# Scan stage: one PSUM tensor per direction with merged masks and copies, and another order at the end of TensorE's step

## The chip, the cores and the metric

One core of one Trainium2 chip runs the whole program. The metric is device time in microseconds (us) of one execution, the median of three runs. A profiled execution stands beside them, and every duration below comes from it.

## The reference

The reference is two blocks over 1024 tokens of width 1024. The first has a mixer (a short convolution beside a recurrence over 8 heads of width 64, run in both directions) and a convolutional feed-forward; the second is attention and pooling. The change touches only the recurrence, which carries a state S of 64 x 64 per head through 256 context tokens and then 1024 tokens:

```python
def step(S, inp):
    r_t, w_t, kk_t, b_t, v_t, k_t = inp
    sa = jnp.einsum("bhvk,bhk->bhv", S, kk_t)
    S = (S * w_t[:, :, None, :] - sa[..., None] * b_t[:, :, None, :]
         + v_t[..., None] * k_t[:, :, None, :])
    return S, jnp.einsum("bhvk,bhk->bhv", S, r_t)
```

It runs forward and in reverse, and the two results y are added.

## The kernel before

The recurrence is computed in chunks of 64 tokens: 20 steps s = 0 to 19, the first 4 over the context (no output y there), the other 16 over the sequence. Both directions x = 0 and x = 1 go through every step side by side. Within a chunk the recurrence becomes matrix products and the inverse of a triangular 64 x 64 matrix per head. The inverse is made in batches of 4 steps: TensorE makes raw products (`blocks`, L1197, in two halves), ScalarE copies them to SBUF (`raw`), SyncE's queue stores them to DRAM (`store_raw`, L1098) and loads them back in another layout (`load_blocks`), VectorE inverts 32 x 32 blocks (`blocks`, L1478, a quarter in each step), and SyncE's queue stores and reloads the result. TensorE and ScalarE then finish the inverse of the chunk u = s + 1 within step s: `level_y` (L1228) makes the last level's first product, ScalarE copies it to `yd`, `last_u` (L1240) makes the second, ScalarE copies it to `ud` (semaphore `u`).

Each direction has four PSUM banks: bank 0 and bank 1 hold the triangular products of the two heads (and bank 0 the transposes of `token_major` and the result of `level_y`), bank 2 holds g, then the state's update in its first half, and z of one head, then y, in its second half. Bank 3 is shared by z of the other head, by `last_u` and by `blocks`.

Every engine has its order of work written out by hand, one loop over s per engine, with semaphores between them. TensorE's step s before the change is: `chain_g_values` (L1249), `token_major` for u (the transposes, L1211), `chain_g_state` (L1261), `triangles` for direction 0 (L1220), `chain_z` (L1272), `triangles` for direction 1, `chain_s` for both (L1283), `blocks` if the step is in `pres`, `level_y`, `chain_y` (L1290; only with s >= 4), a wait for `raw` if the step is in `pres`, `last_u`. `pres` holds four steps: s = 2, 3, 6 and 7 make raw products 6, 7, 8 and 9 (2 to 5 are made ahead of the loop). ScalarE has one copy or pair of copies for each of these parts, in the order in which TensorE makes them; all of its copies have line L1348. VectorE masks the triangular products into `lm` (L1435, one instruction per head and direction), adds the state (`chain_s`, L1441 and L1443), adds y from s = 12 on (L1422; before that ScalarE copies y), and does its quarter of the inverse.

`chain_g_values` of a step waits for `lm`, for the state `s1`, and for `yo`, the reading of the y of the step before, since y lies in the same bank. `chain_y` waits for `s1` of both directions.

The queue of SyncE runs in order as well. Its step s first loads the operands `op` (512 KB) and `vz` (128 KB) of both directions for chunk s + 2 (L1078, L1079; ring of three, so it waits until the step s - 1 is done with them); the step after an odd `pres` also issues `load_blocks`. At its end it does, for a step in `pres`, `store_raw` with 8 DMAs if the number of the raw product is odd (s = 3 and s = 7; it waits for `raw`), and `load_pre` (which waits for `blocks`). So the loads for chunk s + 3 stand behind the store of step s in this queue. `token_major` for chunk u waits for the loads of u.

Of the kernel before, what the change touches and what calls it, by code (L numbers as in the profile page):

```python
# [21 lines left out]
P = 128  # L22
# [10 lines left out]
C = 64  # L33
# [974 lines left out]
def scan(nc, d, t):  # L1008
# [9 lines left out]
    with ExitStack() as st:  # L1018
# [27 lines left out]
        wi = sb("wi", [P, HB // 2 * HB // 2])  # L1046
        bank = [[st.enter_context(nc.psum_tensor(f"c_ps{x}{n}", [P, BANK], F32)) for n in range(4)] for x in DIRS]
        S = lambda name, x: sem(f"{name}{x}")
        half = lambda ap, w=0: ap[:, PAIRS * C * w:PAIRS * C * (w + 1)].rearrange("p (q c) -> p q c", q=PAIRS)
        quad = lambda ap: ap[:].rearrange("p (q w c) -> p q w c", q=PAIRS, w=2)  # L1050
        first = lambda ap: ap[:, 0:PAIRS * HB].rearrange("p (q c) -> p q c", q=PAIRS)
        z_out = lambda x, h: half(bank[x][2 + h], 1)
        slot_of = lambda x, s: (s, SLOTS - 1 - s)[x]
        place = lambda x, u: u // 2 % 2 * 2 + (u % 2, 1 - u % 2)[x]
# [137 lines left out]
        def _(pe):  # L1192
# [18 lines left out]
            def token_major(x, u):  # L1211
                wait(f"loaded{u % 3}_", x, (u // 3 + 1) * 32)
                wait("lm", x, 2 * u)
                wait("yd", x, u)
                out = bank[x][0][:].rearrange("p (q c) -> p q c", q=PAIRS)
                for q in range(PAIRS):
                    mm = nc.tensor.transpose(out[:, q], op_ring[x][u % 3][:, q, PAIR_BK[x]], t["c_ident"])
                mm.then_inc(S("p_bk", x), 1)
# [9 lines left out]
            def level_y(x, u):  # L1228

                wait("lm", x, 2 * u + 2)  # L1230
                wait(f"inv{u // BATCH % 2}_", x, 96 * (u // BATCH // 2 + 1))
# [17 lines left out]
            def chain_g_values(s):  # L1249
                for x in DIRS:  # L1250
                    wait("lm", x, 2 * s + 2)
                    wait("s1", x, s)
                    wait("yo", x, s - NCTX)
# [63 lines left out]
            for s in range(STEPS):  # L1317
                u, more = s + 1, s + 1 < STEPS
                chain_g_values(s)
                if more:  # L1320
                    both_dirs(token_major, u)
                chain_g_state(s)
                if more:
                    triangles(0, u)
                chain_z(s)
                if more:
                    triangles(1, u)
                both_dirs(chain_s, s)
                if s in pres:
                    blocks(pres[s])  # L1330
                if more:
                    both_dirs(level_y, u)
                if has_y(s):
                    chain_y(s)
                if s in pres:
                    for x in DIRS:
                        wait("raw", x, pres[s] - 1)
                if more:
                    both_dirs(last_u, u)

        @block.scalar
        def _(act):
# [33 lines left out]
            def chain_z(x, s):  # L1376
                wait("p_z", x, s + 1)
                for h in HEADS:
                    a = copy(vz[x][s % 3][OF_B[x], h], z_out(x, h)[OF_B[x]], -1.0)
                a.then_inc(S("zc", x), 1)  # L1380

# [13 lines left out]
            for s in range(STEPS):  # L1395
# [3 lines left out]
                both_dirs(chain_g, s)  # L1399
                both_dirs(chain_z, s)  # L1400
                if s in pres:
                    both_dirs(blocks, pres[s])
                if more:
                    both_dirs(level_y, u)
                if NCTX <= s < MET:
                    both_dirs(chain_y, s)
                if more:
                    both_dirs(last_u, u)

        @block.vector  # L1410
        def _(dve):
# [20 lines left out]
            def triangles(x, u):  # L1432
                wait("p_lm", x, u + 1)
                for h in HEADS:
                    TT(lm[x][u % 2][:, h], quad(bank[x][h]), bc(t["c_tri"][:, x], 1, PAIRS), ALU.mult).then_inc(S("lm", x), 1)  # L1435

# [2212 lines left out]
```

## Time and profile before

| what | value |
|---|---|
| median of 3 runs | 2303.59 us (2299.06 to 2304.72) |
| profiled execution, its own time | 2301.86 us |
| its span, first to last instruction | 2300.0 us |
| TensorE busy | 2083.9 us (91%) |
| VectorE busy | 1521.8 us (66%) |
| ScalarE busy | 873.9 us (38%) |
| first matmul of step 0 to last of step 19 | about 535 us to 785 us of the span |

Start times below are us from the start of the span. TensorE's matmul rows carry a line, the tile they write and read, and how many stand in the row; what stands in square brackets is the idle time before the row and what ended it. Consecutive matmuls overlap, so the next row's start, not the row's own end, says how long a group holds the engine.

### The profile page before, as it was taken

The numbers are of one execution on the slowest core, as the hardware profiler recorded it, in microseconds if no ns is written. First come the engines' busy times: TensorE is split into PE (matmuls) and PEld (weight loads), VectorE is DVE, ScalarE is ACT, GpSimd is POOL, SyncE is SP. The second block draws the span as 40 slices with busy tenths as digits, with TensorE's granted clock in tenths as the row PEclk, the third lists the DMA queues.
The fourth block names the chain that finished last, engine by engine and source line by source line (L and its number), as shares of the span: only waits on it lengthen the run. The fifth ranks groups of instructions, "written<-read, shape, count | busy, mean of one in ns | idle before, by whom it ended". The sixth has DMA issues, their size and how long they took to land. (4 is left out here: it accounts for less than half of the span.)

```text
span 2300.0 us, 36974 instructions
## 1 busy us (share of the span) xinstructions
PE 2083.9 (91%) x15096; PEld 1604.1 (70%) x15096; DVE 1521.8 (66%) x2035; ACT 873.9 (38%) x1411; POOL 776.8 (34%) x456
## 2 busy tenths in 40 slices
PE   7779999946878899899999989999899999999898
PEld 2656777735767677688877767887677777776566
DVE  5887767779785446898888891246636665545644
ACT  3434444413444356533333332353524443333320
POOL 0424334400021042777777743434222101111111
PEclk9889999977898899999999999999999999999899
DMA  7463343478765422122212255433212111102512
GB/s 285 173 217 114 106 144 112 133 208 207 199 191 149 149 82 92 46 83 83 83 70 78 83 209 198 147 107 117 76 65 74 56 43 50 65 19 76 186 60 83
DMA packets 181336, 271.16 MB, mean 118 GB/s; under 512 B 74281, under 2 KB 122025, under 8 KB 176817
## 3 DMA queue, kind: packets, MB, share of 16 engines
q1 hardware_dynamic: 176560, 252.02, 33.8%
q10 hardware_dynamic: 4608, 16.78, 2.0%
q8 instruction: 121, 1.98, 0.4%
q14 instruction: 47, 0.38, 0.1%
HBM read 200.53 MB, written 68.23 MB: 117 GB/s over the span
## 5 line engine op out<-in xcount | busy, mean ns | idle before, releaser
L105 PE MATMUL b_ps<-h_hi,b_wpool 128*128 128x512 f32 (+1 forms) x976 | 301.7, 387 | 17.5 <-DVE h_lo L920 7.0
L2956 PE MATMUL g_ps<-g_h_hi,w 128*128 128x512 f32 x784 | 258.1, 401 | 4.9 <-ACT g_q L3149 4.9
L3269 POOL TENSOR_TENSOR w<-raw_down,w 128x1024 fp32r<-128x1024 f32 x38 | 94.1, 2476 | 460.6 <-ACT w L3127 460.6
L105 PEld LDWEIGHTS b_ps<-h_hi,b_wpool 128*128 128x128 f32 x976 | 182.9, 193 | 66.0 <-issue 18.7
L2225 DVE SCALAR_TENSOR_TENSOR e_vars<-grid,vec,e_vars 128x1024 f32<-128x1024 f32 x168 | 216.1, 1286 | 7.5 <-ACT e_vars L1972 4.2
L105 PE MATMUL b_ps<-h_lo,b_wpool 128*128 128x512 f32 (+1 forms) x488 | 184.9, 379 | 0.0
L2956 PEld LDWEIGHTS g_ps<-g_h_hi,w 128*128 128x128 f32 x784 | 147.7, 188 | 39.0 <-ACT g_q L3149 5.6
L2956 PE MATMUL g_ps<-g_h_lo,w 128*128 128x512 f32 x392 | 154.6, 394 | 0.0
L2637 POOL TENSOR_TENSOR g_down_lo<-raw_down,g_down_hi 128x1408 fp32r<-128x1408 f32 x26 | 86.6, 3335 | 141.2 <-ACT g_down_hi L2537 141.2
L2476 PE MATMUL g_pb<-g_z_hi,g_down_hi 128*128 128x512 f32 x286 | 114.6, 401 | 14.7 <-DVE g_down_lo L2714 9.8
L715 POOL TENSOR_TENSOR b_wpool<-raw_in,b_wpool 128x1024 fp32r<-128x1024 f32 x26 | 67.0, 2578 | 173.5 <-ACT b_wpool L513 173.5
L2476 PE MATMUL g_pb<-g_z_hi,g_down_lo 128*128 128x512 f32 x286 | 113.2, 396 | 0.0
L2476 PE MATMUL g_pb<-g_z_lo,g_down_hi 128*128 128x512 f32 x286 | 112.5, 393 | 0.0
L1952 ACT ACTIVATE e_main_hi<-e_raw_up 128x512 fp32r<-128x512 f32 x68 | 41.9, 622 | 172.5 <-DMA e_raw_up<-w_ffn 170.2
L105 PEld LDWEIGHTS b_ps<-h_lo,b_wpool 128*128 128x128 f32 x488 | 94.3, 193 | 17.4 <-issue 2.0
L2066 POOL TENSOR_TENSOR e_main_lo<-e_raw_up,e_main_hi 128x512 fp32r<-128x512 f32 x68 | 92.5, 1364 | 15.6 <-ACT e_main_hi L1952 15.6
L3417 DVE COPY g_pt<-g_pb 128x512 f32<-128x512 f32 (+2 forms) x144 | 74.2, 552 | 19.5 <-PE g_pb L3015 18.3
L3049 PE MATMUL g_ps<-g_h_hi,w 128*128 128x512 f32 x224 | 77.4, 416 | 9.9 <-DVE g_sq L3425 3.3
L2956 PEld LDWEIGHTS g_ps<-g_h_lo,w 128*128 128x128 f32 x392 | 74.0, 189 | 16.2 <-issue 0.7
L1435 DVE TENSOR_TENSOR c_lm<-c_ps,con_mixer 128x512 f32<-128x512 f32 x80 | 51.2, 685 | 47.4 <-PE c_ps L1224 47.1
L3447 DVE SCALAR_TENSOR_TENSOR raw_down<-g_ps,g_gs 128x128 f32<-128x128 f32 x32 | 9.3, 292 | 107.8 <-PE g_ps L3031 107.8
L2274 DVE TENSOR_TENSOR e_z<-e_act_g,combine 128x512 f32<-128x512 f32 x42 | 63.4, 1549 | 22.7 <-ACT e_act_g L1985 22.7
(511 smaller groups left out, 5313.6 us busy)
## 6 DMA issues: line engine op xcount, KB each, us to landing
e_raw_up<-w_ffn SPq DMA_DIRECT2D x22, 1024.0 KB, 4.9
raw_down<-w_down SPq DMA_DIRECT2D x32, 704.0 KB, 4.2
c_op<-ops SPq DMA_DIRECT2D x40, 512.0 KB, 5.0
raw_down<-w SPq DMA_DIRECT2D x38, 512.0 KB, 3.7
b_xin<-ada_rows ACTq DMA_DIRECT2D x32, 512.0 KB, 5.1
raw_in<-w SPq DMA_DIRECT2D x26, 512.0 KB, 4.2
zs<-e_z SPq DMA_DIRECT2D x21, 512.0 KB, 2.6
ops<-b_xin SPq DMA_DIRECT2D x20, 512.0 KB, 5.1
```

The costliest lines, as they stand in the source:

```text
L105: last = nc.tensor.matmul(out, w[:, k, :], x[:, k, cols], start=(k == 0 and n == 0), stop=(k == nk - 1 and n == 2))
L715: TT(weights(s)[1], raw, weights(s)[0].bitcast(F32), ALU.subtract).then_inc(sem("lo"), 1)
L1435: TT(lm[x][u % 2][:, h], quad(bank[x][h]), bc(t["c_tri"][:, x], 1, PAIRS), ALU.mult).then_inc(S("lm", x), 1)
L2066: TT(w_lo[slot], a_of[slot] if i < PLAIN else source[slot], w_hi[slot].bitcast(F32), ALU.subtract).then_inc(sem(f"w_lo{slot}"), 1)
L2225: STT(out=acc, in0=view, scalar=wt, in1=acc, op0=ALU.mult, op1=ALU.add).then_inc(sem("conv"), 1)
L2274: a = TT(z[:, cols(g)], act_g[:, cols(g)], val_of(g, i), ALU.mult)
L2476: mm = nc.tensor.matmul(bank_of(g, j), w[s][:, k], y[:, f], start=(f == 0 and i == 0), stop=(f == NFF - 1 and i == 2))
L2637: nc.gpsimd.tensor_tensor(w_lo[w_slot(n)], raw[:, n % 2], w_hi[w_slot(n)].bitcast(F32), ALU.subtract).then_inc(sem(f"w_lo{n % 2}"), 1)
L2956: mm = nc.tensor.matmul(out_bank, ww[w % 2][:, k], xx[g][:, k], start=(k == 0 and a == 0), stop=(k == KD - 1 and a == 2))
L3049: mm = nc.tensor.matmul(ps[1][:], ww[w % 2][:, k], xx[g][:, k], start=(a == 0 and b == 0), stop=(a == 1 + LAST and b == 2))
L3269: nc.gpsimd.tensor_tensor(w_lo[w % 2], raw[:, w % 2], w_hi[w % 2].bitcast(F32), ALU.subtract).then_inc(sem("lo"), 1)
L3417: nc.vector.tensor_copy(pt[:, h, at // P:to // P].rearrange("p b c -> p (b c)"), turned[u % 2][:, 0:to - at]).then_inc(sem("unturned"), 1)
```

## The change

Three things change, in the scan alone.

The four PSUM banks of a direction become one tensor of 4 banks; `bank[x][n]` is now a slice of it, at the same place. VectorE's mask of the two heads (two instructions of 128 x 512 per direction) becomes one of 128 x 1024 over banks 0 and 1, and `lm` counts one per chunk instead of two. ScalarE's copy of z (two of 64 x 256 per direction) becomes one of 64 x 512 that reads the second halves of banks 2 and 3.

The end of TensorE's step becomes `chain_s`, `level_y`, `last_u`, `chain_y`, and then `blocks` if the step is in `pres`. `blocks` now waits for `u` of this chunk, since `last_u` wrote bank 3 just before. The wait for `raw` moves into the next step, ahead of `chain_z`. ScalarE's order follows: `level_y`, `last_u`, `chain_y`, `blocks`. The order of SyncE's queue and of VectorE stays.

```diff
-        bank = [[st.enter_context(nc.psum_tensor(f"c_ps{x}{n}", [P, BANK], F32)) for n in range(4)] for x in DIRS]
+        banks = [st.enter_context(nc.psum_tensor(f"c_ps{x}", [P, 4 * BANK], F32)) for x in DIRS]
+        bank = [[banks[x][:, BANK * n:BANK * (n + 1)] for n in range(4)] for x in DIRS]
+        z_both = lambda x: banks[x][:, 2 * BANK:4 * BANK].rearrange("p (h w z) -> p h w z", h=2, w=2)[:, :, 1]
...
@@ TensorE: token_major, level_y, chain_g_values
-                wait("lm", x, 2 * u)
+                wait("lm", x, u)
-                wait("lm", x, 2 * u + 2)
+                wait("lm", x, u + 1)
-                    wait("lm", x, 2 * s + 2)
+                    wait("lm", x, s + 1)
...
@@ TensorE: the step
                 chain_g_state(s)
                 if more:
                     triangles(0, u)
+                if s - 1 in pres:
+                    for x in DIRS:
+                        wait("raw", x, pres[s - 1] - 1)
                 chain_z(s)
                 if more:
                     triangles(1, u)
                 both_dirs(chain_s, s)
-                if s in pres:
-                    blocks(pres[s])
                 if more:
                     both_dirs(level_y, u)
+                    both_dirs(last_u, u)
                 if has_y(s):
                     chain_y(s)
                 if s in pres:
                     for x in DIRS:
-                        wait("raw", x, pres[s] - 1)
-                if more:
-                    both_dirs(last_u, u)
+                        wait("u", x, u + 1)
+                    blocks(pres[s])
...
@@ ScalarE
-                for h in HEADS:
-                    a = copy(vz[x][s % 3][OF_B[x], h], z_out(x, h)[OF_B[x]], -1.0)
-                a.then_inc(S("zc", x), 1)
+                copy(vz[x][s % 3][OF_B[x]].rearrange("p h q c -> p h (q c)"), z_both(x)[OF_B[x]], -1.0).then_inc(S("zc", x), 1)
...
                 both_dirs(chain_z, s)
+                if more:
+                    both_dirs(level_y, u)
+                    both_dirs(last_u, u)
+                if NCTX <= s < MET:
+                    both_dirs(chain_y, s)
                 if s in pres:
                     both_dirs(blocks, pres[s])
-                if more:
-                    both_dirs(level_y, u)
-                if NCTX <= s < MET:
-                    both_dirs(chain_y, s)
-                if more:
-                    both_dirs(last_u, u)
...
@@ VectorE: triangles
-                for h in HEADS:
-                    TT(lm[x][u % 2][:, h], quad(bank[x][h]), bc(t["c_tri"][:, x], 1, PAIRS), ALU.mult).then_inc(S("lm", x), 1)
+                TT(lm[x][u % 2][:].rearrange("p h q w c -> p (h q) (w c)"), banks[x][:, 0:2 * BANK].rearrange("p (n z) -> p n z", z=2 * C),
+                   bc(t["c_tri"][:, x].rearrange("p w c -> p (w c)"), 1, 2 * PAIRS), ALU.mult).then_inc(S("lm", x), 1)
```

## Rows read from the trace of the kernel before

**Rows 1.** Waits in the scan, 535 to 786: total us, times, longest

```profile
PE c_ps L1297 <- DVE c_s L1441: 10.2, 13, 1.1
...
PE c_ps L1287 <- ACT c_vz L1348: 0.7, 1, 0.7
```

**Rows 2.** Timeline of TensorE, end of step 12: start, us, line, tiles

```profile
698.96 0.82 PE L1235 MATMUL c_ps<-c_td,c_lm 32*32 32x32 f32 x32
700.55 0.69 PE L1297 MATMUL c_ps<-c_op,c_sc 64*64 64x64 f32 x32 [0.77 <-DVE c_s L1441]
701.18 1.15 PE L1302 MATMUL c_ps<-c_lm,c_vz 128*64 128x64 f32 x32
702.26 0.60 PE L1245 MATMUL c_ps<-c_ud,c_yd 32*32 32x32 f32 x32
702.95 0.69 PE L1256 MATMUL c_ps<-c_vz,c_lm 64*64 64x64 f32 x32
```

**Rows 3.** Timeline of VectorE and ScalarE, end of step 12

```profile
698.00 1.29 DVE L1435 TENSOR_TENSOR c_lm<-c_ps,con_mixer 128x512 f32<-128x512 f32 x2 [0.36 <-PE c_ps L1224]
...
699.45 0.66 ACT L1348 ACTIVATE c_yd<-c_ps 128x128 f32<-128x128 f32 x2 [1.22 <-PE c_ps L1235]
...
699.99 0.41 DVE L1441 TENSOR_TENSOR c_s<-c_sc,c_ps 128x256 f32<-128x256 f32 x1
...
701.91 0.89 DVE L1422 TENSOR_TENSOR c_y<-c_y,c_ps 128x256 f32<-128x256 f32 x2 [1.04 <-PE c_ps L1302]
...
702.75 1.12 ACT L1348 ACTIVATE c_ud<-c_ps 32x128 f32<-32x128 f32 x4 [2.64 <-PE c_ps L1245]
```

**Rows 4.** Groups of instructions by shape, whole program: count, busy us, mean ns, idle

```profile
L2154 DVE TENSOR_TENSOR c_y<-c_y,e_gates 128x1024 f32<-128x1024 f32 x4 | 4.9, 1220 | 1.7 <-PE e_gates L1726 1.7
```

**Rows 5.** Timeline of TensorE, steps 2 to 5: the rows that blocks and loads touch

```profile
572.02 0.44 PE L1235 MATMUL c_ps<-c_td,c_lm 32*32 32x32 f32 x16 [0.76 <-DVE c_lm L1435]
...
575.36 1.12 PE L1217 MATMUL c_ps<-con,c_op 128*128 128x128 f32 x4 [0.84 <-DMA c_vz<-vts]
...
582.16 0.92 PE L1206 MATMUL c_ps<-c_pre 64*64 64x64 f32 x45
...
586.24 1.13 PE L1256 MATMUL c_ps<-c_vz,c_lm 64*64 64x64 f32 x32
...
602.28 1.12 PE L1217 MATMUL c_ps<-con,c_op 128*128 128x128 f32 x4 [0.25 <-DMA c_vz<-vts]
```

**Rows 6.** Timeline of TensorE, steps 7 and 9

```profile
633.73 1.16 PE L1206 MATMUL c_ps<-c_pre 64*64 64x64 f32 x64
634.83 0.60 PE L1235 MATMUL c_ps<-c_td,c_lm 32*32 32x32 f32 x32
...
651.33 1.09 PE L1217 MATMUL c_ps<-con,c_op 128*128 128x128 f32 x8
```

**Rows 7.** Timeline of SyncE's queue: first store of raw, last load of chunks 6, 10

```profile
584.69 6.10 SPq L1104 DMA_DIRECT2D pb<-c_raw  x8
...
594.39 0.58 SPq L1079 DMA_DIRECT2D c_vz<-vts  x1
...
635.57 6.43 SPq L1104 DMA_DIRECT2D pb<-c_raw  x8
...
643.84 0.59 SPq L1079 DMA_DIRECT2D c_vz<-vts  x1
```

**Rows 8.** DMA issues of 594.3 to 594.8: KB, us from issue to landing

```profile
c_vz<-vts SPq DMA_DIRECT2D x1, 128.0 KB, 7.8
```

**Rows 9.** DMA issues of 643.8 to 644.3

```profile
c_vz<-vts SPq DMA_DIRECT2D x1, 128.0 KB, 7.0
```

**Rows 10.** Stretch 712.6 to 719.4: us, TensorE busy (instructions), granted clock, DMA

```profile
712.60:719.40 6.80, 6.77 (x156) 0.55 0.63 98
```

**Rows 11.** Timeline of TensorE ahead of that stretch and in it

```profile
709.66 0.37 PE L1224 MATMUL c_ps<-c_op 64*128 64x128 f32 x1 [1.57 <-issue]
...
713.69 1.97 PE L1302 MATMUL c_ps<-c_lm,c_vz 128*64 128x64 f32 x32
```

## The prediction

> **What bounds the kernel now.** I read the page first: TensorE is busy 91% of the span and every other engine less, and the scan lies between 535 and 785 us. Then the waits of that stretch, to see which of TensorE's idle times the change can touch. The largest that repeats stands ahead of `chain_y`: 13 of the 16 steps that have a y wait there for VectorE's state, 10.2 us together [rows 1]. Then the timeline of one step. The reader is to see one chain in it [rows 2, 3]: the masks of direction 1 start at 698.00 and end at 699.29; behind them in VectorE's order come both directions' state updates, and the second add ends at 699.99 + 0.41 = 700.40. `chain_y` starts at 700.55, after 0.77 us of idle TensorE. Then 1.71 us of `chain_y` (700.55 to 702.26), 0.60 us of `last_u`, and the next step at 702.95. Last I read SyncE's queue, since a moved step moves its DMAs: TensorE waits for loads of `vz` at the transposes of step 3 (0.84 us) and of step 5 (0.25 us) [rows 5], so these loads have no slack at all.
>
> **The merged instructions.** A pair of masks takes 1.29 us from its start to its end [rows 3]. One VectorE instruction of 128 x 1024 that reads two PSUM banks takes 1.22 us elsewhere in this program [rows 4]. So a mask is done 0.07 us earlier. Bounds: nothing, if the broadcast over eight groups costs the 0.07; and 0.14, the whole fixed cost of an instruction (an estimate from 0.41 us for 256 elements [rows 3] and 1.22 for 1024: 1.05 ns per element and 0.14 us beside them), if the pair overlapped nowhere. I take 0.07, the difference of the two rows. It lies on the chain masks, state, `chain_y`.
>
> The Trainium skill, in "VectorE: DVE Perf Modes", section "The TRN2 errata", gives an fp32 `tensor_tensor` of N elements (N + 151) / 0.96 ns, so that one instruction fewer would save 157 ns. By that sum each of the 13 waits would lose 0.16 instead of 0.07 us, 1.2 us more in all, if nothing else ended them; the rows show a pair in 1.29 and not in 1.38 us.
>
> The merged copy of z has no row like it. A pair of ScalarE's smaller copies takes 0.66 us [rows 3], so it saves between nothing and 0.33 per direction; nearest is VectorE's 0.07 for a merge of two. But it is covered: TensorE does `triangles` of direction 1 between `chain_z` and `chain_s`, and `chain_s` waited for z just once, 0.7 us [rows 1], in step 19, which has no `triangles`. There it gives about 0.1 us. Without the cover it would give the same in every step. The cover stays.
>
> **last_u moved ahead of chain_y, an ordinary step.** Where it goes there are 0.77 us of idle. It needs `yd`, which ScalarE copies from 699.45 to 700.11 [rows 3], direction 1 last, and the 0.07 us of the mask doesn't help, since the first copy holds up the second. Then about 0.13 us for the semaphore (700.40 to 700.55 is 0.15 for one) and half of `last_u`, 0.27: it ends at about 700.51. `chain_y` could start at 700.55 - 0.07 = 700.48. So it starts at 700.51 instead of 700.55: `last_u` fits into the old wait almost exactly.
>
> Behind `chain_y`, though, `last_u` was the cover for reading y. The two adds of y run from 701.91 to 702.80, 0.54 us beyond the end of `chain_y` at 702.26 [rows 2, 3]; ScalarE's copies in steps 4 to 11 are about as long. `chain_g_values` waits for `yo` of both directions, and now nothing lies between. It starts at 702.22 + 0.54 + 0.13 = 702.89, before 702.95. The wait has only changed its place. Gain 0.06 us per step, 13 steps: -0.8 us. If both semaphore delays are 0.05 instead of 0.13 it is 0.14 per step, -1.8; if the state's wait would have been absorbed elsewhere, up to +0.5 us (the 0.54 of the reading) in each of the few steps where TensorE's own issue gap stood ahead of `chain_y`.
>
> **blocks at the end of the step, TensorE.** Steps 6 and 7 have no wait ahead of `chain_y` now, because `blocks` (633.73 to 634.83) hides the state. After `chain_s` they take 1.10 + 0.54 (`level_y`, 0.60 less what the next group overlaps, as in 1.16 and 1.10) [rows 6] + 1.71 + 0.60 = 3.95 us. In the new order: 1.55 (from 698.96 to 700.51 as above) + 1.71 + 1.10 = 4.36, with y's reading behind `blocks`. +0.4 us each, +0.8.
>
> In steps 2 and 3 there is no y. `blocks` waits for `u`: ScalarE needs 1.12 us for the four `ud` copies [rows 3], half of which starts when the first `last_u` ends. From the end of `chain_s`: `last_u` of direction 0 ends at 1.23, the copies run from 1.35 to 2.47, `blocks` from 2.53 to 3.63. Step 3 took 586.24 - 582.16 = 4.08 us, a matmul short of 64 in its first row, so with an issue gap in it [rows 5]: -0.45 if the gap goes away, 0 if not. Step 2 is held by late masks (572.02) [rows 5], then `yd`, `last_u`, `ud` and `blocks` follow in a row to about 574.7, and the transposes of direction 1, which now start at 575.36 behind a load, start at about 575.85: +0.5. Together 0 to +0.5.
>
> **blocks at the end of the step, SyncE's queue.** This is the largest term. `store_raw` in steps 3 and 7 waits for `raw`, and behind it stand 8 stores (6.1 and 6.4 us of issue) and then the loads of chunks 6 and 10 [rows 7].
> Step 3: `blocks` now ends at 582.16 + 0.5 (the shift from step 2) + 3.63 = 586.3; with 0.7 for the raw copy of direction 0 (as from 634.83 to 635.57) the store moves from 584.69 to about 587.0, by 2.3 us. The last load of chunk 6 was issued at 594.39 and landed 7.8 us later, at 602.2 [rows 8], and the transposes waited for it until 602.28 [rows 5]. All of the 2.3 us come through: the scan is then 2.3 us late, whatever it had gained before.
> Step 7: `blocks` ended 1.10 after `chain_s`, now 4.36 after it; the store moves by 3.2 us against `chain_s`, of which the longer step takes up 0.4. The last load of chunk 10 landed at 643.84 + 7.0 = 650.84 [rows 9]; the transposes of direction 1 began halfway through the row of 651.33, at 651.85 [rows 6]: 1.0 us of slack. Stall 3.2 - 0.4 - 1.0 = 1.8 us.
> Bounds of the two: nothing for both, if the DMA engines and not the issue set the landing; 2.3 and 2.8 if the gaps and landings fall badly. I take 2.3 and 1.8, because one is a chain that is already tight. The load of chunk 12 in step 11 is held by the inverse and not by this; it gives back about 0.6 us, the wait that stood there and is now absorbed.
>
> **Sum.** Late load in step 5, with steps 0 to 3 in it: +2.3. Steps 6 and 7: +0.8. Late load in step 9: +1.8. Step 11: -0.6. The ordinary steps -0.8, the last step's z -0.1. Total +3.4 us. The profiled execution took 2301.86 us (span 2300.0), which gives 2305.3; its own time lies 1.7 us below the median of the runs, so the forecast for the median is 2303.6 + 3.4 = 2307. What a measurement here can tell from no change is 0.3%, 6.9 us.
>
> **Rivals.**
> *B, the loads land in time.* Landing took 7.8 us at one place and 7.0 at the other [rows 8, 9], so it isn't a constant, and a later issue may find the DMA engines freer. Then both stalls go, and steps 0 to 7 leave 0 to +1.3: with -0.9 for the rest the time is 2303 to 2304. Against it: the transposes of step 5 waited on just this load.
> *C, faster.* The new wait for y stays hidden, and `last_u` is simply gone from the path: 13 x 0.60 = -7.8 us, 2296. It decides if reading y ends within 0.1 us of `chain_y`, or TensorE's issue gaps (the one of 1.57 us is one [rows 11]) fall just there, and the clock stays up. Against it: 702.80 is 0.54 us after 702.26.
> *D, slower, by the clock.* Between 712.6 and 719.4 the granted clock was 0.55, close to the lower of its two levels, 1.2 GHz, after an idle of 1.57 us ahead of 709.66; the second half of `chain_y` took 1.97 us there against 1.15 [rows 2, 10, 11], 0.82 us lost in 1.9. So 3.4 us at the low level cost about 1.4. The two stalls of about 2 us and the new 0.65 ahead of each step's start come with no work beside them. From three more such pieces on: 3.4 + 3 x 1.4 = +7.6 us, 2311; with six, 2315.
> The Trainium skill, in "TensorE: Matmul & The Clock Gate", section "HAM oscillation", says that a wait for DMA between groups of matmuls can throttle the array again so that the next group starts cold. By that the two late loads are the place where D would begin.
> *E, that the change doesn't do what it says,* is excluded in one part only: the matmuls are the same in number, so no work leaves TensorE.
>
> **How the numbers follow.** The forecast 0.38 and B 0.10 end within 0.3%: 0.48. C 0.22 is faster, D 0.30 slower (the clock's pattern in the scan is uneven, so both are large). The likeliest case's own range is 2303 to 2310. For eight in ten the range goes from C's 2296 to just beyond D with six pieces, 2316.
>
> **What would show each step.** Right: the wait ahead of L1297 gone or below 0.1 us in ordinary steps, and a new one of 0.6 to 0.7 ahead of L1256 that ends with L1422 or ScalarE's copy of y; masks at 1.2 us each; stores of raw near 587 and near 641; waits for `vz` at L1217 of about 2.5 us in step 5 and 1.8 in step 9. Wrong: no wait at L1217 there (B), no wait ahead of L1256 (C), or a mean clock over the scan clearly above or below the one before with other terms as I have them (C or D). What I can't read from this trace is where TensorE's issue gaps fall after the change; they would move the sum most.

## The result, and the profile of the changed kernel

The changed kernel takes 2309.79 us (median of 7 runs, 2305.26 to 2316.88) against 2301.70 for the kernel before on the same chip (7 runs, 2292.83 to 2306.13). The ratio is 1.0042, 95% interval 1.0025 to 1.0059: slower by 9.7 us, somewhere between 5.8 and 13.6. That lies within the range of 2296 to 2316, and 3 us above the forecast of 2307, but the forecast gave +3.4 us, a result "within 0.3%", as the likeliest. The change costs about three times that, and falls just on the side of the slower cases. That the time itself came so near is in part luck: the forecast started from 2303.59 us, the median of three runs of the kernel before, and its seven runs here have 2301.70. One run of `e13_u_ahead_again` below took 2645 us at a granted clock of 0.737 instead of 0.95, which its ratio below leaves out and its median does not.

Where it shows first is the end of step 12, the same step as in [rows 2] and [rows 3]. TensorE's timeline of the changed kernel (start us, length us, line, what is computed, idle time ahead of it):

```profile
709.98 0.76 PE L1237 MATMUL c_ps<-c_td,c_lm 32*32 32x32 f32 x32
710.79 0.76 PE L1247 MATMUL c_ps<-c_ud,c_yd 32*32 32x32 f32 x32
711.50 0.69 PE L1299 MATMUL c_ps<-c_op,c_sc 64*64 64x64 f32 x32
712.12 1.15 PE L1304 MATMUL c_ps<-c_lm,c_vz 128*64 128x64 f32 x32
713.89 0.75 PE L1258 MATMUL c_ps<-c_vz,c_lm 64*64 64x64 f32 x32 [0.61 <-DVE c_y L1422]
```

The lines have moved by two: `level_y` is L1237, `last_u` L1247, `chain_y` L1299 and L1304, `chain_g_values` L1258. Compare with [rows 2]: the 0.77 us ahead of `chain_y` are gone, `last_u` stands in them, and 0.61 us have appeared ahead of `chain_g_values`, waiting for VectorE's add of y. From the start of `level_y` to that of `chain_y` it was 700.55 - 698.96 = 1.59 us and is 1.52; from `level_y` to the next `chain_g_values` it was 3.99 and is 3.91.

VectorE in the same step, which answers to [rows 3]:

```profile
709.01 1.23 DVE L1434 TENSOR_TENSOR c_lm<-c_ps,con_mixer 128x1024 f32<-128x1024 f32 x1 [0.42 <-PE c_ps L1226]
...
712.86 0.89 DVE L1422 TENSOR_TENSOR c_y<-c_y,c_ps 128x256 f32<-128x256 f32 x2 [1.04 <-PE c_ps L1304]
```

And the waits of the scan, 535 to 792, which answer to [rows 1] (total us, times, longest):

```profile
PE c_ps L1219 <- DMA c_vz<-vts: 5.9, 4, 3.4
...
PE c_ps L1258 <- DVE c_y L1422: 4.3, 7, 0.6
...
PE c_ps L1258 <- ACT c_y L1351: 3.4, 6, 0.6
...
PE c_ps L1208 <- ACT c_ud L1351: 1.6, 2, 0.9
...
PE c_ps L1289 <- ACT c_vz L1351: 0.7, 1, 0.7
...
PE c_ps L1299 <- DVE c_s L1441: 0.6, 1, 0.6
```

13 waits of 10.2 us ahead of `chain_y` have become one of 0.6; in their place 13 waits for y, 4.3 + 3.4 = 7.7 us, stand ahead of the next step. The row that matters is the one for the loads: 5.9 us in four waits, 1.7 in three before. The wait for z in the last step is 0.7 us as it was.

The groups by shape in the same stretch show the merged instructions (times, then busy us and mean ns of one):

```profile
L1434 DVE TENSOR_TENSOR c_lm<-c_ps,con_mixer 128x1024 f32<-128x1024 f32 x38 | 46.2, 1224 | 59.0 <-PE c_ps L1226 58.9
...
L1351 ACT ACTIVATE c_vz<-c_ps 64x512 f32<-64x512 f32 x40 | 23.7, 593 | 29.7 <-PE c_ps L1280 29.2
```

Now the loads. SyncE's queue of the changed kernel, which answers to [rows 7]:

```profile
592.07 4.82 SPq L1106 DMA_DIRECT2D pb<-c_raw  x8
...
600.52 0.59 SPq L1081 DMA_DIRECT2D c_vz<-vts  x1
...
646.87 6.38 SPq L1106 DMA_DIRECT2D pb<-c_raw  x8
...
655.09 0.58 SPq L1081 DMA_DIRECT2D c_vz<-vts  x1
```

The scan of this execution began at 538.18 and that of the kernel before at 535.19 (the first `chain_g_values`), so 3.0 us are to be taken off when the two are compared. The stores of raw come 4.4 us later in step 3 (592.07 against 584.69) and 8.3 later in step 7 (646.87 against 635.57), the last loads behind them 3.1 and 8.3. They landed 7.7 and 7.2 us after their issue, where [rows 8] and [rows 9] have 7.8 and 7.0:

```profile
c_vz<-vts SPq DMA_DIRECT2D x1, 128.0 KB, 7.7
...
c_vz<-vts SPq DMA_DIRECT2D x1, 128.0 KB, 7.2
```

So of these two loads the landing has hardly changed, only the issue. TensorE in steps 3, 5, 7 and 9, which answers to [rows 5] and [rows 6]:

```profile
584.51 0.76 PE L1237 MATMUL c_ps<-c_td,c_lm 32*32 32x32 f32 x32
585.33 0.40 PE L1247 MATMUL c_ps<-c_ud,c_yd 32*32 32x32 f32 x13
587.85 0.65 PE L1247 MATMUL c_ps<-c_ud,c_yd 32*32 32x32 f32 x19 [2.12 <-issue]
589.42 1.98 PE L1208 MATMUL c_ps<-c_pre 64*64 64x64 f32 x64 [0.93 <-ACT c_ud L1351]
...
606.07 1.11 PE L1219 MATMUL c_ps<-con,c_op 128*128 128x128 f32 x4 [0.67 <-DMA c_vz<-vts]
608.24 1.11 PE L1219 MATMUL c_ps<-con,c_op 128*128 128x128 f32 x4 [1.06 <-DMA c_vz<-vts]
...
640.94 0.86 PE L1237 MATMUL c_ps<-c_td,c_lm 32*32 32x32 f32 x32
...
645.74 0.46 PE L1208 MATMUL c_ps<-c_pre 64*64 64x64 f32 x16 [0.55 <-issue]
...
660.44 1.12 PE L1219 MATMUL c_ps<-con,c_op 128*128 128x128 f32 x4 [3.43 <-DMA c_vz<-vts]
662.31 1.12 PE L1219 MATMUL c_ps<-con,c_op 128*128 128x128 f32 x4 [0.75 <-DMA c_vz<-vts]
```

What to see: the transposes of step 9, which ran all eight at once in [rows 6], wait 3.43 + 0.75 us. And each four of them take 1.11 or 1.12 us, as long as all eight did there: they start at the low clock. Four stretches behind that stall (length, TensorE busy with the number of instructions, granted clock, DMA share, GB/s), in the changed kernel:

```profile
657.00:660.40 3.40, 0.01 (x2) 0.75 1.00 279
660.40:664.00 3.60, 2.81 (x32) 0.50 1.04 344
664.00:668.00 4.00, 4.00 (x92) 0.81 0.88 335
668.00:672.00 4.00, 3.72 (x152) 1.00 0.49 86
```

0.50 is the 1.2 GHz level and 1.00 the 2.4 GHz one. So the first stretch behind the wait was run at the low level, and a part of the next: the transposes cost 1.12 + 1.12 = 2.24 instead of 1.09 us, and the two groups behind them 1 us more than at full clock (`chain_g_state` 1.13 against 0.69, the first `triangles` 1.67 against 1.16). That is 2 us that no row of waits shows, on top of the 4.2 waited.

### The profile page after: what moved, and what is told of

Same layout as the page of the kernel before. It is cut to its first block and busy times, and to the rows that moved or that the text cites. A ratio compares the mean times of both kernels' runs of the same rounds, so it can differ in the third digit from the quotient of the medians.

```text
span 2308.0 us, 36898 instructions
## 1 busy us (share of the span) xinstructions
PE 2090.3 (91%) x15096; PEld 1610.0 (70%) x15096; DVE 1517.8 (66%) x1995; ACT 872.4 (38%) x1371; POOL 775.4 (34%) x456
## 3 DMA queue, kind: packets, MB, share of 16 engines
q8 instruction: 121, 1.98, 0.4%
## 5 line engine op out<-in xcount | busy, mean ns | idle before, releaser
L1434 DVE TENSOR_TENSOR c_lm<-c_ps,con_mixer 128x1024 f32<-128x1024 f32 x40 | 48.5, 1223 | 59.0 <-PE c_ps L1226 58.9
L2956 PEld LDWEIGHTS g_ps<-g_h_lo,w 128*128 128x128 f32 x392 | 73.9, 189 | 16.2 <-issue 0.7
```

Of the source, the lines that this page charges most:

```text
L1434: TT(lm[x][u % 2][:].rearrange("p h q w c -> p (h q) (w c)"), banks[x][:, 0:2 * BANK].rearrange("p (n z) -> p n z", z=2 * C), bc(t["c_tri" ...
L2956: mm = nc.tensor.matmul(out_bank, ww[w % 2][:, k], xx[g][:, k], start=(k == 0 and a == 0), stop=(k == KD - 1 and a == 2))
```

## The experiments

All were timed in five rounds against the kernel before, on three occasions, in which it had medians of 2295.47 us (`e1` to `e4`), 2296.59 (`e5`, `e6`, `e7`, `e9`) and 2297.68 (`e10` to `e13`). Each ratio is against the runs of it taken beside that kernel, so it is not exactly the ratio of these medians. Theory Q of the expectations is the one of the forecast with its size corrected: the late stores of raw, through the loads queued behind them, make the loss, and the order of `last_u` and `chain_y` only moves a wait. Rivals: the new order itself costs it (Y: clock, issue gaps, waits elsewhere), or the merged instructions do (M).

**1. Halves of the change.** `e1_merge_only` has the merged tensors, masks and z copies in the old order. `e2_order_only` has the new order with pairs of instructions.

> The merged masks and z copies alone, in the old order of every engine. Theory Q (the store of raw products is late and the operand loads behind it in SyncE's queue land late): nothing in that queue moves, so -2 to 0 us against the kernel before, masks at 1.22 us, the wait ahead of chain_y at 0.70 instead of 0.77 us. Rival M (a merged instruction over two banks holds something up): +4 to +8 us here.

> The new order alone, with the old pairs of masks and copies. Theory Q: as the changed kernel, +6 to +10 us against the kernel before; waits for vz at the transposes of steps 5 and 9 of 1.5 to 4 us each. Rival M: within 2 us of the kernel before.

Measured: merges alone 2294.70 us, ratio 0.9995 (0.998 to 1.001). Order alone 2305.33 us, 1.004 (1.0026 to 1.0054). So the whole loss belongs to the order, and the merges are worth nothing that can be measured. The wait ahead of `chain_y` did not fall to the 0.70 us expected for the merges alone; it is still 0.77, but `level_y` ahead of it is as much shorter (0.76 after 0.82), and from its start to that of `chain_y` it is 1.53 us (729.32 - 727.79) after 1.59. The order alone shows the same stalls as the changed kernel:

```profile
604.94 1.11 PE L1217 MATMUL c_ps<-con,c_op 128*128 128x128 f32 x4 [0.18 <-DMA c_vz<-vts]
...
607.26 1.11 PE L1217 MATMUL c_ps<-con,c_op 128*128 128x128 f32 x4 [1.21 <-DMA c_vz<-vts]
...
657.54 0.76 PE L1217 MATMUL c_ps<-con,c_op 128*128 128x128 f32 x4 [2.54 <-DMA c_vz<-vts]
...
659.82 1.12 PE L1217 MATMUL c_ps<-con,c_op 128*128 128x128 f32 x4 [1.52 <-DMA c_vz<-vts]
```

**2. last_u ahead, blocks where they were.** `e3_u_ahead`, run a second time as `e13_u_ahead_again`, on top of the changed kernel (TensorE's part; the wait for `raw` ahead of `chain_z` goes, and ScalarE's copies take the same order):

```
...
                 both_dirs(chain_s, s)
+                if s in pres:
+                    blocks(pres[s])
                 if more:
                     both_dirs(level_y, u)
+                if s in pres:
+                    for x in DIRS:
+                        wait("raw", x, pres[s] - 1)
+                if more:
                     both_dirs(last_u, u)
                 if has_y(s):
                     chain_y(s)
-                if s in pres:
-                    for x in DIRS:
-                        wait("u", x, u + 1)
-                    blocks(pres[s])
...
```

> The merges, and last_u ahead of chain_y, but blocks stays ahead of level_y as before. Theory Q: SyncE's queue is as before, so -2 to +1 us against the kernel before; the y wait ahead of L1256's group is about 0.6 us and the wait ahead of chain_y is gone. Rival Y (the new wait for y, with no work beside it, lowers the clock and costs more than the old one): +3 to +8 us.

> Again the kernel with the merges and last_u ahead of chain_y, blocks ahead of level_y; it was 0.34% slower the first time, which theory Q does not explain. Theory Q alone: -2 to +2 us against the kernel before. Theory Y beside it: +6 to +8 us again.

Measured: 2305.34 us, 1.0034 (1.0015 to 1.0054), and again 2303.62 us, 1.0027 (1.0011 to 1.0043). This speaks against theory Q in its pure form, and for Y as far as the size goes: with the stores in their old place the kernel is still slower by some 0.3%. Part of it is in step 7 of `e3_u_ahead`, where the old order had no wait at all:

```profile
641.03 0.60 PE L1247 MATMUL c_ps<-c_ud,c_yd 32*32 32x32 f32 x32 [0.92 <-ACT c_yd L1350]
...
643.92 0.69 PE L1258 MATMUL c_ps<-c_vz,c_lm 64*64 64x64 f32 x32 [0.57 <-ACT c_y L1350]
```

ScalarE copies raw ahead of `yd`, so `last_u` waits 0.92 us behind `blocks`, and then the wait for y comes too: 1.5 us in step 7, 0.70 + 0.57 in step 6, about 3 us of the 6 to 8. Where the other half goes is not shown.

**3. The stores moved behind the loads.** `e4_store_behind` is the changed kernel with one edit in SyncE's queue; `e5_before_store_behind` is the same edit on the kernel before:

```
                         load(x, s + 2)
+                if s - 1 in pres:
+                    if pres[s - 1] % 2:
+                        store_raw(pres[s - 1] // 2)
+                    if pres[s - 1] + 2 < 2 * NBATCH:
+                        load_pre(pres[s - 1] + 2)
...
-                if s in pres:
-                    if pres[s] % 2:
-                        store_raw(pres[s] // 2)
-                    if pres[s] + 2 < 2 * NBATCH:
-                        load_pre(pres[s] + 2)
```

> The changed kernel with one more edit: the store of raw products and the load of the next raw operands go behind the operand loads of the following step in SyncE's queue. Theory Q: the waits for vz at the transposes of steps 5 and 9 go (they are 1.7 and 4.2 us in the changed kernel), so it is 4 to 6 us faster than the changed kernel, +2 to +5 us against the kernel before. Rival Y: within 2 us of the changed kernel, +6 to +10 us.

> The kernel before with the store of raw products and the load of the next raw operands behind the operand loads of the following step in SyncE's queue. Theory Q: this helps only where the store was late. In the kernel before just 0.25 us in step 5 hung on it, so -2 to +1 us. Rival S (the other place in the queue is better in itself, whatever TensorE's order): -3 us or more, by as much as it gained on the changed kernel.

Measured: 2297.83 us, 1.0004 (0.9986 to 1.0022) on the changed kernel; 2293.40 us, 0.9997 (0.9978 to 1.0015) on the kernel before. The edit gives back the whole 0.4% where the stores were late and nothing where they were not. SyncE's queue of `e4_store_behind` shows the last load of chunk 6 at 587.03, and the store behind it:

```profile
587.03 0.59 SPq L1081 DMA_DIRECT2D c_vz<-vts  x1
590.10 5.68 SPq L1106 DMA_DIRECT2D pb<-c_raw  x8
```

No transpose of its scan waits for a load, while the 13 waits for y are the same 7.7 us as in the changed kernel. So these waits alone do not make a loss, and the late loads are needed for that of the changed kernel. Another rival is excluded too: a late store also feeds VectorE's inverse later. In `e4_store_behind` the two stores come 2.3 and 2.9 us later than in the kernel before, counted from the first `chain_g_values`, and nothing is lost; and in the changed kernel VectorE waits for no DMA in the whole scan.

**4. The late store alone.** `e10_before_late_store` is the kernel before, where SyncE's store in steps 3 and 7 also waits for `u`, as it does in effect in the new order:

```
                     wait("raw", x, 2 * T)
+                    wait("u", 0, late)
+                    wait("u", 1, late)
...
-                        store_raw(pres[s] // 2)
+                        store_raw(pres[s] // 2, s + 2)
```

> The kernel before, with one wait more in SyncE's queue: in steps 3 and 7 the store of raw products also waits until ud of both directions is copied, some 2.5 to 3.5 us after raw is ready. No compute engine's order changes. Theory Q: the late store alone makes the slowdown, +5 to +9 us against the kernel before, with waits for vz of some us in steps 5 and 9. Rival Y (TensorE's new order itself costs it): -1 to +2 us.

Measured: 2301.21 us, 1.0019 (1.0004 to 1.0034). With TensorE's order untouched, step 9 gets the same first stall, to the hundredth by coincidence. The loss is just short of the 5 to 9 us expected:

```profile
650.71 1.11 PE L1219 MATMUL c_ps<-con,c_op 128*128 128x128 f32 x4 [3.43 <-DMA c_vz<-vts]
```

`e12_blocks_last` has the old order of `last_u` and `chain_y`, and `blocks` alone at the end of the step.

> The kernel before with blocks alone moved to the end of the step, behind last_u; last_u stays behind chain_y. Theory Q: the store is late as in the changed kernel, +6 to +10 us. Rival Y (last_u ahead of chain_y and the wait for y cost it): -1 to +2 us.

Measured: 2304.69 us, 1.0037 (1.0019 to 1.0055). The store comes at 593.21 and 649.34, and the waits of the scan are:

```profile
PE c_ps L1217 <- DMA c_vz<-vts: 7.7, 4, 2.7
...
PE c_ps L1206 <- ACT c_ud L1350: 4.0, 4, 1.1
```

So blocks at the end is enough for nearly all of the loss, with `last_u` in either place. The late store alone makes about half of it by the medians, but the intervals of the two overlap. The waits for loads do not explain the other half: they are 6.5 us in `e10_before_late_store` (0.46, 1.65, 3.43 and 0.99) and 5.9 in the changed kernel. What this kernel has and `e10_before_late_store` does not are the four waits of `blocks` for `u` and a gap in TensorE's issue of 2.24 us ahead of `blocks` in step 3, of which more below.

**5. Something to do during the wait for y.** `e6_fill_y` (on `e3_u_ahead`) and `e7_fill_y_store` (on `e4_store_behind`) put the transposes of direction 0 ahead of `chain_g_values`:

```
+                if more:
+                    token_major(0, u)
                 chain_g_values(s)
                 if more:
-                    both_dirs(token_major, u)
+                    token_major(1, u)
```

> The kernel with last_u ahead of chain_y and blocks ahead of level_y (the merges too), and the transposes of direction 0 moved ahead of chain_g_values, into the new wait for y. Theory W (the new wait, idle with nothing in it, is what the order costs in an ordinary step): the wait of 0.6 us ahead of chain_g_values falls to about 0.1 us in 15 steps, -6 to -8 us against the same kernel without this edit, so -1 to +1 us against the kernel before. Rival: the wait only moves to the next group, and it stays at +6 to +8.

> The changed kernel with both edits: stores of raw behind the operand loads, and the transposes of direction 0 ahead of chain_g_values. Theories Q and W together: no wait for vz in steps 5 and 9, no wait for y, ordinary steps of about 9.7 us instead of 10.2; -4 to -8 us against the kernel before. If W is wrong: as with the store alone, 0 to +2 us.

Measured: 2298.73 us, 1.0009 (0.9989 to 1.0029), and 2296.32 us, 1.0005 (0.9987 to 1.0024). The wait for y is gone but for one of 0.6 us in each. Against `e3_u_ahead` (1.0034 and 1.0027) the first of them lost its loss, as its expectation had it, though the intervals overlap; against `e4_store_behind` (1.0004) the second gained nothing, and the 4 to 8 us expected did not come. The last rows of a late step of `e7_fill_y_store`, no idle time ahead of either:

```profile
755.82 0.66 PE L1219 MATMUL c_ps<-con,c_op 128*128 128x128 f32 x4
756.51 0.69 PE L1258 MATMUL c_ps<-c_vz,c_lm 64*64 64x64 f32 x32
```

The shortest late steps take 9.6, 9.7 and 9.8 us; in the changed kernel they take 10.3, 10.6 and 10.7. Yet the time is that of the kernel before. Steps 0 to 12 have a mean of 12.9 us in it (167.6 / 13), no less than before (167.8 / 13): there TensorE and VectorE wait for each other, `level_y` for the masks behind the inverse (8.2 us in 7 waits) and VectorE for the products that it masks (22.2 us in 16). Six steps with 0.6 us less are 3.6 us, 0.16%, below what five rounds can tell.

`e11_late_steps` uses this order only from step 12 on, the merged instructions everywhere, and the old order before.

> The merges; steps 0 to 11 in the old order; from step 12 on last_u ahead of chain_y and the transposes of direction 0 ahead of chain_g_values. Theory V (steps 0 to 12 are bound by VectorE's inverse, so TensorE's order pays only behind them): ordinary late steps of 9.7 us instead of 10.5, and -3 to -6 us against the kernel before. Rival: TensorE's own issue gaps take the gain back, -1 to +1 us.

Measured: 2295.41 us, 0.999 (0.9976 to 1.0003). It has the best ratio of all, but is not clear of the kernel before; 3 to 6 us were expected, and 2 are measured.

**6. The changed kernel again.** `e9_after_again`, for the spread of the profile.

> The changed kernel once more, for a second profile and a comparison on the same chip as the two above. Theory Q: again about 15.6 us for step 5 and 16.7 us for step 9, and waits for vz of 1.7 and 4.2 us in them; +6 to +10 us against the kernel before. If those waits were chance in one execution, the two steps take 13 to 14 us here.

Measured: 2305.72 us (2298.96 to 2315.69), 1.0044 (1.0027 to 1.006). The transposes wait in steps 5 and 9 again, in its timeline of TensorE (direction 0 of step 5 waits 1.69 us more):

```profile
608.62 1.12 PE L1219 MATMUL c_ps<-con,c_op 128*128 128x128 f32 x4 [0.96 <-DMA c_vz<-vts]
...
662.49 1.11 PE L1219 MATMUL c_ps<-con,c_op 128*128 128x128 f32 x4 [2.65 <-DMA c_vz<-vts]
```

The scan as one stretch, columns as in the stretches above, has a granted clock of 0.81 in this profile:

```profile
535.00:790.00 255.00, 212.45 (x5650) 0.81 0.58 165
```

**All of them side by side.** One profile is one execution, and the scan's length scatters by more than the effect. The table is worked out from the starts of `chain_g_values` in each timeline: the two steps that use the loads behind the stores, steps 0 to 12 together, and the way from step 0 to step 19, in us. The column "VectorE" is what VectorE waited in steps 0 to 12 for the triangular products that it masks.

| kernel | stores late | step 5 | step 9 | 5 + 9 | steps 0 to 12 | VectorE | to step 19 | ratio |
|---|---|---|---|---|---|---|---|---|
| changed | yes | 15.6 | 16.7 | 32.3 | 175.7 | 34.1 | 243.9 | 1.0042 |
| e9 (the same) | yes | 15.9 | 15.4 | 31.3 | 181.8 | 34.9 | 255.0 | 1.0044 |
| e2 order only | yes | 15.5 | 16.7 | 32.2 | 176.4 | 30.4 | 246.1 | 1.0040 |
| e12 blocks last | yes | 15.6 | 17.3 | 32.9 | 174.6 | 29.8 | 241.9 | 1.0037 |
| e10 late store only | yes | 15.2 | 17.0 | 32.2 | 171.5 | 25.6 | 238.1 | 1.0019 |
| before | no | 13.5 | 13.9 | 27.4 | 167.8 | 20.7 | 240.7 | 1 |
| e1 merges only | no | 14.0 | 11.5 | 25.5 | 167.7 | 23.9 | 232.6 | 0.9995 |
| e4 store behind | no | 14.0 | 11.4 | 25.4 | 167.4 | 23.0 | 237.9 | 1.0004 |
| e5 before, store behind | no | 12.9 | 10.7 | 23.6 | 171.8 | 25.1 | 241.6 | 0.9997 |
| e6 filled | no | 12.4 | 14.4 | 26.8 | 170.1 | 24.6 | 237.5 | 1.0009 |
| e7 filled, store behind | no | 13.9 | 15.1 | 29.0 | 167.6 | 22.2 | 231.5 | 1.0005 |
| e11 late steps | no | 16.2 | 13.4 | 29.6 | 169.1 | 23.7 | 237.5 | 0.9990 |
| e3 last_u ahead | no | 11.5 | 10.9 | 22.4 | 170.6 | 26.3 | 240.3 | 1.0034 |
| e13 (the same) | no | 14.9 | 13.2 | 28.1 | 172.9 | 27.1 | 245.9 | 1.0027 |

The five kernels with late stores need 31.3 to 32.9 us for steps 5 and 9, the nine others 22.4 to 29.6: means of 32.2 and 26.4, 5.8 us apart, and no sum of one group lies in the other. Step 9 makes 3.9 of that and step 5 1.9.

Where a late load costs can be read from VectorE. Its waits for TensorE's products in steps 0 to 12 (total us, times, longest), the kernel before and the changed one:

```profile
DVE c_lm L1435 <- PE c_ps L1224: 20.7, 15, 5.8
...
DVE c_lm L1434 <- PE c_ps L1226: 34.1, 18, 7.1
```

And the first mask of step 9 in the two:

```profile
654.20 1.29 DVE L1435 TENSOR_TENSOR c_lm<-c_ps,con_mixer 128x512 f32<-128x512 f32 x2 [2.17 <-PE c_ps L1224]
...
666.14 1.23 DVE L1434 TENSOR_TENSOR c_lm<-c_ps,con_mixer 128x1024 f32<-128x1024 f32 x1 [6.96 <-PE c_ps L1226]
```

The transposes come late, then the triangular products, and VectorE, which has done its quarter of the inverse, stands still for 7.0 us where it had stood for 2.2. In the five kernels with late stores this wait of step 9 is 5.3 to 7.6 us, in the nine others 0.7 to 4.9. In step 5 the groups do not part so: the kernel before waits 5.8 us there as it is, and `e1_merge_only` waits 2.2 us for loads in that step and loses nothing. The totals put the kernels in nearly the order of the timed ratios: 29.8 to 34.9 us where 0.4% is lost, 25.6 to 27.1 where it is 0.2 to 0.3%, 20.7 to 25.1 where it is nothing.

The first four rows have a mean of 177.1 us for steps 0 to 12, and the seven with ratios of 0.999 to 1.0009 (the one before among them) one of 168.8: 8.3 us. Over the whole way it is 246.7 against 237.0, 9.7 us, which is what the timed runs say; with a scatter of 10 us and more within each group, so close an agreement is luck.

## Why the mechanism of the prediction held and its size did not

*The merged masks.* Forecast 1.22 us and 0.07 earlier; measured 1.224, and in `e1_merge_only` `level_y` to `chain_y` is shorter by 0.06. Right, and without effect on the time, as the first experiment shows. (In the changed kernel the same distance, 1.52 us, is set by the end of `last_u` and says nothing of the masks.) The Trainium skill's (N + 151) / 0.96 ns ("VectorE: DVE Perf Modes", "The TRN2 errata") gives by estimate 1224 ns for one instruction of 1024 elements, which the trace agrees with to the nanosecond; by the same rule two of 512 would take 1381 ns one after the other, where the pair took 1.29 us, so the saving is 0.07 us, less than half of the 157 ns.

*The z copies.* Forecast about 0.1 us in the last step; measured none (a wait of 0.7 us before and after), though a direction's two copies of 372 ns became one of 593. Wrong, and without weight.

*last_u ahead of chain_y.* The forecast was a swap of one wait for another: `chain_y` started 1.52 us after `level_y` (1.55 forecast), and the wait for y is 0.57 to 0.61 us, 13 times (0.6 to 0.7 forecast). Right. The gain, 0.06 us per step in the forecast, is 0.08 in step 12 by the rows, too little to be seen in the time. Case C falls with it: `last_u` had hidden the reading of y, and the time bought ahead of `chain_y` was paid back behind it. In `e4_store_behind`, with the loads in time, no gain is left to see (1.0004). The bound for short semaphore delays, 0.14 us per step, counts only one of the two delays: by its own rows it is 0.17, -2.2 us and not -1.8.

*blocks in steps 6 and 7, TensorE.* Forecast +0.4 us each. In step 7 it was 4.78 us from the end of `chain_s` to the next `chain_g_values` (633.73 to 638.51) and is 5.19 (640.94 to 646.13), with an issue gap of about 0.6 in either: +0.41. Right there.

*Step 11.* The wait for the load of chunk 12 is gone, as forecast, but the step takes 16.5 us after 16.2: the gain of 0.6 did not come. That the inverse holds this step, as the forecast had it, the trace does not show: VectorE waits 1.25 + 2.87 us for TensorE in it, and TensorE has issue gaps of 2.19 + 1.47 us.

*blocks at the end, SyncE's queue.* The mechanism was right: the store of raw waits, the loads behind it in the queue go out late, land 7.7 and 7.2 us after issue, and the transposes of steps 5 and 9 wait. This was also named as the largest term. Its size is where the forecast failed, in three places:
- The store of step 3 was to move by 2.3 us and moved by 4.4, the last load behind it by 3.1. TensorE was late itself by then, so that the transposes waited 0.67 + 1.06 = 1.7 us and not 2.5; but the second four start 3.0 us later than before (608.24 - 538.18 against 602.28 - 535.19), where 2.3 was forecast. The steps from `chain_s` to the end of `blocks` were added at full clock and without a gap, 3.63 us. `chain_s` ended at 584.51 and `blocks` at 591.40, 6.9 us: a gap in TensorE's issue of 2.12 us fell into `last_u`, and `blocks` took 1.98 instead of 1.10 at the low clock. `e10_before_late_store`, without that gap, has its store 4.3 us after `chain_s` (583.83 - 579.53), as against 7.6 in the changed kernel. In the order before, such a gap behind `blocks` did not delay the store; now two more groups of TensorE and ScalarE's copies of `ud` stand ahead of it. That this gap falls into `last_u` was to be foreseen, as the last section shows.
- Step 7's store was to move by 3.2 us against `chain_s`. It came 1.84 us behind it before and 5.9 after (646.87 - 640.94): 4.1. The transposes were also reached 1.6 us sooner after `chain_s` of step 7 (about 656.95 - 640.94, against 651.33 - 633.73), as step 8 took 10.2 us and not 12.2; before, it had an issue gap of 1.47 us. From the two the stall of 1.8 us was 4.2.
- What follows a stall was priced at nothing in the likeliest case. The stretches above show the low clock in the 3.6 us behind the stall of step 9 and in a part of the next 4.0, which made the work there 2 us longer. The Trainium skill's page "TensorE: Matmul & The Clock Gate" ("HAM oscillation") says that after a wait for DMA the next group of matmuls starts cold; 0.50 from 660.4 to 664.0 agrees with that.

So in step 9 the stall and the slow work behind it took 4.2 + 2 = 6 us where the sum had 1.8. Not all of it lengthens the scan. The steps are 13.9 and 16.7 us long, 2.8 apart, and the kernel before had an issue gap of 3.01 us in just this step; over all profiles the step is 3.9 us longer with late stores.

*The sum.* From step 0 to step 19 the two profiles differ by 3.2 us (243.9 against 240.7), by chance the 3.4 of the forecast. Counted from the first `chain_g_values`, the changed kernel is 3.0 us behind at the transposes of step 5, 7.5 at those of step 9 (662.31 - 538.18 against 651.85 - 535.19, the forecast's start of direction 1) and 8.0 at the end of step 12 (175.7 against 167.8). Steps 13 to 18 then take 68.2 us after 72.9, where the mean of the seven kernels without a loss is 68.3: that stretch was slow in the profile of the kernel before. The spans differ by 8.0, of which 3.0 lie ahead of the scan, where nothing was changed, and 1.8 behind step 19. The timed runs say 9.7. The end of one pair of profiles could not have given the size; the first 13 steps come near to it.

*The rivals.* B (loads in time, 2303 to 2304): excluded in the changed kernel; `e4_store_behind` makes its condition true by hand and gives what B said, no change. (B's sum leaves out the -0.6 of step 11; with it, it is 2302 to 2303.) D (slower, by the clock, after the late loads): the result fell on its side, and the low clock behind the stall is shown. How much of the loss is the clock is not settled. For it: TensorE makes the same matmuls in steps 0 to 12, and was busy with them 143.9 us after 138.2, so 5.8 of the 8.0 us between the two profiles are slower work and 2.2 are idle time; the granted clock there is 0.82 after 0.88. Against it: `e12_blocks_last` loses as much with 135.9 us busy at 0.88. Over the four kernels with the full loss and the seven with none the means are 142.8 and 139.4 us, 3.4 of the 8.3. D counted the clock with 4.2 us; it may have been right in that, while the forecast put it at nothing.

*What stays open.* Why `e3_u_ahead` loses 0.3% with early stores: 3 us are the two waits in each of steps 6 and 7, the rest is not placed. That filling the wait for y gave it back (`e6_fill_y`) speaks for that wait, that `e4_store_behind` has the same wait and no loss speaks against it. What makes the other half of the loss beside the late store (0.19% alone), the waits of `blocks` for `u`, the issue gap of step 3 or the clock, is open, and the split itself rests on intervals that overlap.

## What to carry over

Before a group is moved later, ask which transfer waits for its result and what stands behind that transfer in the queue: here a group of 1.1 us, moved behind two others and the copies that it now waits for, made a store 4 to 5 us late and with it loads that two later steps needed, and a reorder of the queue alone gave the whole loss back. A wait that is filled with work from elsewhere comes back where that work had been the cover. When a forecast rests on the length of one stretch in one profile, look for issue gaps in it and count at which matmul they stand, since they stay at that count when the groups around them are reordered; and price a stall of TensorE with the low clock behind it.

## What the runs showed of the hardware

A VectorE instruction over two PSUM banks (128 x 1024, 1224 ns) and a ScalarE one (64 x 512, the second halves of two banks, 593 ns against two of 372) take no longer than the pairs within one bank that they replace (1.29 us for the two masks); crossing the bank costs nothing that the rows show. Merging two instructions that ran back to back saved 0.07 us on VectorE, though one alone took 686 ns on average. The four landing times of a 128 KB load that are shown here are 7.0 to 7.8 us, two issued early and two late.

TensorE's issue gaps, up to 3.8 us with nothing in the profile that it waited for, have fixed places. In the second profile of the changed kernel two of them stand ahead of the same matmuls of the same groups as in the first, where they are 2.12 (587.85, shown above) and 1.47 us (697.76):

```profile
587.37 0.65 PE L1247 MATMUL c_ps<-c_ud,c_yd 32*32 32x32 f32 x19 [2.39 <-issue]
...
698.72 0.43 PE L1247 MATMUL c_ps<-c_ud,c_yd 32*32 32x32 f32 x8 [1.92 <-issue]
```

Counted in TensorE's matmuls from the start of step 0, the gaps of over 1 us of the changed kernel stand behind 973, 1355, 2105, 3235, 3359, 3486, 3987 and 4865 of them, those of the kernel before behind 222, 1350, 2105, 2608, 2859, 3360, 3486, 3988, 4368, 4870 and 5246; as some records are missing, a count can be off by a few. The distances are whole multiples of about 125.5 matmuls (2105 - 973 = 9 x 125.8, 3486 - 2105 = 11 x 125.5), and so they are in all 14 profiles. Which of these places shows a gap, and how long it is, differs from one profile to the next. What makes them no run here shows. The order of the groups does not move them: behind matmul 973 the kernel before has 0.46 us of idle time within `blocks` of step 3, and in the new order the same count falls into `last_u`, ahead of the store, with 2.12 and 2.39 us.
